# Softplus buffers in the slots of the later output weights, and the first output weights split during attention

## What was changed

`sp_a` moves to the raw slot of the second block of output weights, the high part of `sp_b` to the raw slot of the third and its low part to that of the fourth. The high and low slot of the first block are thereby free in attention, and its split is issued there: on both engines at the end of the seventh pair of heads (p = 6). The raw loads of the second to fourth block wait for `c_done`: the second for 22 of 24, the other two for all 24.

```diff
@@ buffers
-        o_sq, o_so = (S_Q % RING) * SUB * 4, ((S_O + 3) % RING) * SUB * 4
-        sp_a = [at("sp_a_hi", [P, 768], F32R, o_raw + o_so), at("sp_a_lo", [P, 768], F32R, o_raw + o_so + 768 * 4)]
-        sp_b = [at("sp_b_hi", [P, 1792], F32R, o_hi + o_sq), at("sp_b_lo", [P, 1792], F32R, o_lo + o_sq)]
+        o_so = [o_raw + ((S_O + j) % RING) * SUB * 4 for j in range(4)]
+        sp_a = [at("sp_a_hi", [P, 768], F32R, o_so[1]), at("sp_a_lo", [P, 768], F32R, o_so[1] + 768 * 4)]
+        sp_b = [at("sp_b_hi", [P, 1792], F32R, o_so[2]), at("sp_b_lo", [P, 1792], F32R, o_so[3])]
@@ loads (SyncE)
-                    if s0 + j == S_O + 3:
-                        sp.wait_ge(c_done, 3 * (NH // 2) - 2)
+                    if s0 + j > S_O:
+                        sp.wait_ge(c_done, 3 * (NH // 2) - (2 if s0 + j == S_O + 1 else 0))
                     load(sp, s0 + j, sub3(s0 + j, DT, CW), in_columns(w, c0 + j * CW))
@@ ScalarE
                 weights(p, 2)
+                if p == NH // 2 - 2:
+                    split_hi(act, S_O)
             o_round(NH // 2 - 1)
-            for j in range(4):
+            for j in range(1, 4):
                 split_hi(act, S_O + j)
@@ VectorE
                 if p + 1 < NH // 2:
                     softplus(p + 1, 0)
+                if p == NH // 2 - 2:
+                    split_lo(dve, S_O)
             o_minus(NH // 2 - 1)
-            for j in range(4):
+            for j in range(1, 4):
                 split_lo(dve, S_O + j)
```

## What the kernel has to compute

```python
def stick_breaking_attention(q, k, v):      # 16 heads of 64
    for i in range(S // Q_BLOCK):
        z = einsum('bhqd,bhkd->bhqk', qb, kb) * scale
        causal = kpos[None, :] < qpos[:, None]
        log_beta = log_sigmoid(z)
        log_keep = where(causal, log_beta - z, 0.0)
        log_after = cumsum(log_keep, axis=3, reverse=True) - log_keep
        a = where(causal, exp(log_beta + log_after), 0.0)
        outs.append(einsum('bhqk,bhkd->bhqd', a, vb))

# layer 1
q = split_heads(h @ w_q[b])
o = stick_breaking_attention(q, k_sh, v_sh)
x = x + merge_heads(o) @ w_o[b]
h = rmsnorm(x, g_ffn[l])
x = x + moe_swiglu(h, w_router, moe_in, moe_out)
```

## Where the time went without the edit

| what | before |
|---|---|
| median of 3 runs | 2055.79 us (2051.91 to 2056.09) |
| the profiled execution's own time; its span | 2052.94 us; 2051.1 us |
| TensorE, VectorE, ScalarE busy | 93%, 64%, 53% of the span |
| mean granted TensorE clock | 0.957 of full |
| end of the last sums of attention (`c_done` full) | 687.43 us |
| load of the fourth block of output weights issued | 678.35 us |
| projection matmuls 0.63 us each, spaced 0.43 us | 694.5 to 697.3 us |
| the same later: 0.39 us each, spaced 0.23 us | from 697.6 us |
| first block of output weights: VectorE's sum over its first column | 701.65 us, 7.1 us after the first matmul |

### Its profile

The page is one execution under the profiler, slowest core; times in us unless marked ns, Lnnn a source line. Parts: engine busy times, 40 slices in busy tenths (PEclk is TensorE's granted clock), DMA queues, the critical chain, the costliest instruction groups (busy, mean ns, idle before and its releaser), DMA issues.

```text
span 2051.1 us, 31284 instructions
## 1 busy us (share of the span) xinstructions
PE 1910.6 (93%) x11305; PEld 1671.6 (81%) x11305; DVE 1307.1 (64%) x1346; ACT 1094.7 (53%) x1230; POOL 147.6 (7%) x140
## 2 busy tenths in 40 slices
PE   6899999989899886999999999999999999999991
PEld 5788888859666675999988999988999998999891
DVE  6433332542544416888866888776888777888764
ACT  5322222332566423666655766666667566766562
POOL 1000000000000000111100111101011101111100
PEclk8999999989999886999999999999999999999996
DMA  6122421422000015999888899888998888989784
GB/s 206 62 87 81 140 78 61 129 82 94 31 1 1 21 42 181 303 311 310 286 279 299 304 306 310 289 300 294 308 310 306 299 287 304 309 302 309 275 278 186
DMA packets 242317, 428.80 MB, mean 209 GB/s; under 512 B 13552, under 2 KB 64800, under 8 KB 241712
## 3 DMA queue, kind: packets, MB, share of 16 engines
q1 hardware_dynamic: 237984, 416.86, 60.3%
q0 software_dynamic: 3104, 10.55, 1.4%
q10 hardware_dynamic: 1136, 0.06, 0.0%
HBM read 418.77 MB, written 8.65 MB: 208 GB/s over the span
## 4 chain that ended last, share of the span: by engine, by line
PE 87%; DVE 5%; DMA 3%; ACT 2%; issue 2%; POOL 1%; POOLq 0%; SPq 0%; ACTq 0%; DVEq 0%
PE psum L1764 23%; PE psum L1765 9%; PE psum L317 8%; PE psum L319 8%; PE psum L318 8%; PE psum L1783 7%; PE psum L1785 7%; PE psum L1784 7%; PE psum L1628 2%; PE psum L1595 1%; DMA sel_rows<-h_dram,tok_i 1%; PE psum L1758 1%; DMA mw_raw<-in_moe_out_dram 1%; PE psum L1556 1%; PE psum L1558 1%
## 5 line engine op out<-in xcount | busy, mean ns | idle before, releaser
L1301 DVE TENSOR_TENSOR mw_lo<-mw_raw,mw_hi 128x1024 fp32r<-128x1024 f32 x675 | 845.7, 1290 | 122.7 <-ACT mw_hi L815 118.1
L815 ACT ACTIVATE mw_hi<-mw_raw 128x1024 fp32r<-128x1024 f32 x675 | 690.3, 1055 | 193.3 <-DMA mw_raw<-in_moe_out_dram 102.2
L1764 PE MATMUL psum<-x_sel,mw_hi 128*128 128x288 f32 x1792 | 452.1, 343 | 11.7 <-DVE mw_lo L1301 7.7
L1765 PE MATMUL psum<-x_sel,mw_lo 128*128 128x144 f32 x1792 | 414.9, 232 | 0.0
L1764 PEld LDWEIGHTS psum<-x_sel,mw_hi 128*128 128x128 f32 x1792 | 342.1, 191 | 17.2 <-DVE mw_lo L1301 8.2
L1765 PEld LDWEIGHTS psum<-x_sel,mw_lo 128*128 128x128 f32 x1792 | 347.5, 194 | 2.3
L1764 PE MATMUL psum<-hid,mw_hi 128*128 128x288 f32 x896 | 234.9, 351 | 0.0
L317 PE MATMUL psum<-hT_hi,w_hi 128*128 128x512 f32 x496 | 198.8, 401 | 18.7 <-DVE hT_lo L1032 18.7
L1765 PE MATMUL psum<-hid,mw_lo 128*128 128x144 f32 x896 | 210.1, 234 | 0.0
L312 DVE TENSOR_TENSOR w_lo<-raw,w_hi 128x2048 fp32r<-128x2048 f32 x55 | 125.4, 2288 | 112.6 <-ACT w_hi L307 112.6
L318 PE MATMUL psum<-hT_lo,w_hi 128*128 128x512 f32 x496 | 195.6, 394 | 0.0
(11 more groups left out here) (266 smaller groups left out, 2488.3 us busy)
## 6 DMA issues: line engine op xcount, KB each, us to landing
mw_raw<-in_moe_in_dram SPq DMA_DIRECT2D x448, 512.0 KB, 5.0
mw_raw<-in_moe_out_dram SPq DMA_DIRECT2D x224, 512.0 KB, 5.0
raw<-in_ffn_in_dram SPq DMA_DIRECT2D x22, 1024.0 KB, 5.2
raw<-in_w_kv_dram SPq DMA_DIRECT2D x8, 1024.0 KB, 5.3
raw<-in_ffn_out_dram SPq DMA_DIRECT2D x8, 768.0 KB, 4.5
raw<-in_ffn_out_dram SPq DMA_DIRECT2D x8, 640.0 KB, 4.2
raw<-in_w_q_dram SPq DMA_DIRECT2D x4, 1024.0 KB, 5.1
raw<-in_w_o_dram SPq DMA_DIRECT2D x4, 1024.0 KB, 5.1
```

Source lines behind the costliest of these rows:

```text
L815: act.activation(mw_hi[:, off % MR, :], mw_raw[:, off % MR, :], ACT.Copy).then_inc(m_hi, 1)
L1301: dve.tensor_tensor(mw_lo[:, off % MR, :], mw_raw[:, off % MR, :], mw_hi[:, off % MR, :].bitcast(F32), ALU.subtract).then_inc(m_lo, 1)
L1764: pe.matmul(both, whi, x, start=start_, stop=False, skip_group_check=True)
L1765: return pe.matmul(o[:, 0:NW], wlo, x[:, 0, :], start=False, stop=stop_, skip_group_check=True)
```

## Expected

At the seam, the first output weights' split was taken as the wait that ends last. From 2055.79 us, 3.4 (wait) to 4.8 (with up to 1.4 of clock) and half a microsecond further gave 2051.4 us, range 2047.5 to 2054.8.

## On the chip

Run time stayed within half a per cent, down by 0.42%.

Five timings of each kernel, taken for this comparison, gave 2045.33 us (2041.46 to 2050.39) for the changed kernel and 2054.33 us (2051.55 to 2056.09) for the one before: ratio 0.9958, 95% interval 0.9938 to 0.9977. The change made the kernel faster, by 9.0 us between the medians, and the measured time lies under the forecast range.

The account below looks back on a forecast made before the run.

Parts of the forecast that it names:

- as foretold (3.4): Seam between attention and output projection: with the first weight split moved out, the projection starts at about 691.1, 3.4 us less.
- foretold: up to 1.4: First projection matmuls, 694.5 to 697.3 us: the dip to the lower clock may vanish with less idle time, up to 1.4 us.
- The hiding places: Gaps late in attention: ScalarE's 2.58 us holds 1.83 us of split, VectorE's 4.35 holds 2.23, delaying nothing on attention's chain.
- three late megabyte loads stay hidden: Loads waiting for attention: the last two land by about 693 and 698, splits end near 702, TensorE wants them after 719.
- Everything later hangs on the projection and moves with it: All after the output projection: moves with its earlier start, giving 3.4 to 4.8 us in all.
- 2055.79 us was a high draw: Whole kernel before: its profiled execution (2052.94) lies below the median 2055.79, so the forecast goes half a microsecond further.

## Afterwards

### Why the prediction was wrong in its size, and right at the seam

- **Measured against foretold.** The forecast was 2051.4 us with a range of 2047.5 to 2054.8; the comparison gave 2045.33 us against 2054.33, 9.0 us less. The direction was right, the gain twice the 4.4 us that were expected. Of the 6.1 us between forecast and measured time, 1.5 are the kernel before itself, which was taken at 2055.79 us and came out at 2054.33, and 4.6 are the gain.
- **Main cause of the gain.** The part of the 9.0 us that the traces show again and again is some 4.8 us, from the first block's split taken out of the seam between attention and the output projection. TensorE's wait there fell from 4.91 to 1.42 us, 3.5 us, as foretold (3.4), and the matmuls behind it no longer ran at 1.2 GHz, 1.3 us (foretold: up to 1.4; in a trace with the split alone put back the dip cost 2.7). The rest of the 9.0 us is the varying length of the expert stage, and twelve further timings did not show it. With the buffers moved and the split left in its old place the wait was 4.91 us again and the kernel took 2051.69 us against 2051.18. With the old kernel's wait filled by matmuls the projection's matmuls took 0.39 us at once, as at the full clock, which shows that the idle stretch brings the dip.
- **The hiding places.** That both halves of the split fit into gaps, and that three late megabyte loads stay hidden, was right: ScalarE kept 0.78 us of idle time, VectorE 1.06, and the last block was split by 699.1 us, some 30 us before TensorE came to it.
- **The step that failed: "Everything later hangs on the projection and moves with it".** The prediction took the whole rest of the kernel as a block that is moved and not changed. Up to the expert stage it did move: that stage started 5.3 us earlier (795.28 instead of 800.56 us, and 794.79 in a second trace). But the stage is no rigid block. It took 1250.5 us before and 1244.3 after in the two traces first compared, of which 3.4 us are less time at the lower clock and 5.7 us shorter waits, with 2.9 us against them elsewhere. So in the traces 5.3 of the 11.5 us came from the front and 6.2 from the expert stage. Of the 5.3, 0.8 are an earlier end of attention, which varies by 2.5 us between traces of kernels with the same attention and is not shown to be a gain of the change.
- **The part from the expert stage does not last.** Twelve further timings of the changed kernel ran from 2041.58 to 2055.59 us, median 2048.81, against 2051.18 us for 27 of the kernel before. With the next tokens chosen one step earlier in both, the change was worth 0.4 us; with 6.1 us of delay ahead of the expert stage in both, 9.0 us. All 17 timings of the changed kernel have a mean of 2047.96 us, the 32 of the kernel before 2052.04: 4.1 us apart, give or take some 2, near what was gained ahead of the stage and under half of the 9.0 first measured. That the first five timings came out 9.0 apart was chance in good part.
- **How a small shift changes the stage.** With that earlier choice of tokens, 6.1 us of extra work on VectorE ahead of the stage made the kernel before 9.6 us slower, and in the changed kernel neither 3.0 nor 6.1 us of it made a difference that stands clear of the spread (-2.8 and +1.0 us in the medians). In eleven traces the stage ran from 1236.6 to 1262.8 us; less half of the time at 1.2 GHz and less TensorE's waits of over 1.2 us it is 1213.7 to 1220.5 us in all. The dips lie where TensorE waits between pairs or for fetched rows and behind a run of 24 very small matmuls, and two executions of the same kernel have them in different lengths: from 1000 to 1020 us the granted clock was 0.91 in one trace of the changed kernel and 0.83 in the other, with TensorE counted busy for all 20 us in both. The Trainium skill, "TensorE: Matmul & The Clock Gate", section "Part 1: The HAM clock gate", says that the gate's watching runs freely and does not start anew with a kernel, so that one kernel meets it differently from execution to execution; these two traces agree.
- **The range.** It was 7.3 us wide, from three timings within 4.2 us of each other and one trace. Twelve timings of the changed kernel alone spread over 14 us, and their median, 2048.81 us, would have lain within it: that 2045.33 us fell outside was in part the luck of five timings. The remark that 2055.79 us was a high draw was right in direction (27 timings of the same kernel: 2051.18), and half a microsecond was too little for it.
- **Open.** Why a given shift makes the stage's dips long or short was not resolved, and neither was whether the changed kernel has a somewhat wider spread by itself.

### What to carry to other kernels

Where a stage begins with a wait for weights that were in memory long before, move their split into a gap of the stage ahead, and find a place for whatever temporary held their slot; the wait and the clock dip behind it both go. Do not carry a gain through a long stage with dips and tight fetches one for one: add a spread for that stage, taken from many timings rather than from one trace. And look at the tight fetches first: asking for the next tokens' rows one step earlier brought the kernel before from 2053.87 to 2039.95 us, more than the change itself.

### What the runs showed that was not expected

- **Fetched rows that come just too late.** From issue to landing they took 3.6 to 8.9 us in the trace of the kernel before. Where TensorE waited 1.5 us or more for them in one of the first three pairs, that pair took 304.1 to 308.4 us; in the others of the first six traces it took 299.7 to 302.1 us.
- **A delay that cost nothing that can be seen.** With the earlier choice of tokens, 3.0 us of useless work on VectorE ahead of the expert stage: 2036.78 us (six executions from 2036.52 to 2043.70) against 2039.56 without it (2037.66 to 2042.28, another set of timings). The kernel before each time took 2052.48 and 2053.87 us, and so the delay is not shown to have made the kernel faster.
- **Matmuls in an idle stretch that made it slower.** 20 unread matmuls in TensorE's wait took nothing from the projection, which even began at the full clock, and yet the kernel took 2062.54 us against 2051.18, with 27.2 us lost to the lower clock and 21.9 us of waits in the expert stage. One of these waits, 1.98 us, came at the second matmul of a pair, where the kernels without extra matmuls show none over 0.1 us. The same kind of wait, 1.7 to 2.6 us in each of three pairs, came with 23 matmuls put ahead of the projection (2061.21 us). Both have a longer TensorE program ahead of the expert code; whether its place is the cause was not tried.
- **A low clock without idle time.** In the changed kernel's first trace TensorE counted as busy for 20.00 of 20 us and still got 0.91 of its clock. The 24 matmuls of three columns that fetch what is known of the next tokens (`row_gate`, `pick`) stand there, and the matmuls behind them take 0.53 us instead of 0.34. No run left these small matmuls out, so that they bring the dip is not shown. Two rows of the timeline, then the stretch of 20 us:

```profile
1008.19 2.73 PE L1748 MATMUL psum<-row_gate,pick 128*128 x24
1010.78 0.53 PE L1768 MATMUL psum<-hid,mw_hi 128*128 128x288 f32 x1
...
1000.00:1020.00 20.00, 20.00 (x128) 18.74 (x127) 14.41 (x21) 10.69 (x11) 3.81 (x4) 0.91 0.79 258
```
